# S5 columns moved forward in the projection order, with S5 products, block states and head means spread between projection chunks

**Trace summary.** How to read it: one execution, slowest core, us unless ns; L and a number is a source line. 1 busy time by engine, 2 the same in 40 slices (tenths; PEclk the granted TensorE clock), 3 DMA queues, 4 the chain that set the end, 5 groups by cost and what they waited for, 6 DMA issues and landing times.

```text
span 335.5 us, 7013 instructions
## 1 busy us (share of the span) xinstructions
PE 318.3 (95%) x2854; PEld 270.9 (81%) x2854; DVE 218.7 (65%) x493; ACT 100.8 (30%) x206; POOL 43.1 (13%) x81
## 2 busy tenths in 40 slices
PE   4999998999999999899999999999999999989991
PEld 3788887878888897788988888878888889878990
DVE  3489499956625984858659546674643588586644
ACT  5242200150430011495215500124222010169421
POOL 3004850006000000233000000000500000022000
PEclk9699999999999999999999999999999999999998
DMA  7988722232543522789936573232346162498803
GB/s 274 289 279 298 278 91 98 69 122 74 154 120 87 182 76 65 262 109 268 400 122 185 164 244 96 93 96 91 108 128 180 23 187 69 102 276 153 251 3 129
DMA packets 43601, 52.83 MB, mean 157 GB/s; under 512 B 21040, under 2 KB 22640, under 8 KB 43568
## 3 DMA queue, kind: packets, MB, share of 16 engines
q1 hardware_dynamic: 40400, 45.71, 43.6%
q0 software_dynamic: 1728, 6.29, 8.4%
q10 hardware_dynamic: 1440, 0.37, 0.5%
HBM read 47.31 MB, written 4.72 MB: 155 GB/s over the span
## 4 chain that ended last, share of the span: by engine, by line
PE 83%; DVE 6%; ACT 4%; DMA 4%; issue 1%; POOL 0%; DVEq 0%; POOLq 0%
PE pr L571 47%; PE pr L880 9%; PE pr L592 3%; DMA w_lo<-in_w_out 3%; PE wk L701 2%; PE pr L860 2%; PE wk L672 2%; PE wk L778 2%; DVE att L1445 1%; PE wk L716 1%; PE wk L705 1%; DMA parm<-in_par 1%; PE wk L654 1%; PE wk L770 1%; PE wk L629 1%; PE wk L641 1%
## 5 line engine op out<-in xcount | busy, mean ns | idle before, releaser
L571 PE MATMUL pr<-h,wring 128*128 128x264 f32 x736 | 171.6, 389 | 0.0
L571 PEld LDWEIGHTS pr<-h,wring 128*128 128x128 f32 x736 | 137.2, 190 | 25.0 <-issue 1.5
L880 PE MATMUL pr<-a_hi,w_hi 128*128 128x264 f32 x96 | 27.7, 289 | 0.6 <-DMA w_lo<-in_w_out 0.6
L880 PE MATMUL pr<-a_hi,w_lo 128*128 128x264 f32 x96 | 27.2, 283 | 0.0
L880 PE MATMUL pr<-a_lo,w_hi 128*128 128x264 f32 x96 | 27.2, 283 | 0.0
L1070 ACT ACTIVATE zs<-pr 128x264 f32<-128x264 f32 x16 | 6.2, 390 | 68.6 <-PE pr L571 65.7
L999 ACT ACTIVATE v<-pr 128x264 f32<-128x264 f32 x12 | 4.7, 388 | 47.3 <-PE pr L571 47.3
L880 PEld LDWEIGHTS pr<-a_hi,w_hi 128*128 128x128 f32 x96 | 18.1, 188 | 0.9 <-DVE x L1603 0.8
L1445 DVE COPY_PREDICATED att<-masks,wk 128x512 f32<-128x512 int32 x20 | 17.7, 954 | 1.0
L880 PEld LDWEIGHTS pr<-a_lo,w_hi 128*128 128x128 f32 x96 | 18.1, 188 | 0.1
L880 PEld LDWEIGHTS pr<-a_hi,w_lo 128*128 128x128 f32 x96 | 18.0, 188 | 0.0
(11 more groups left out here) (283 smaller groups left out, 504.4 us busy)
## 6 DMA issues: line engine op xcount, KB each, us to landing
wring<-in_w_in SPq DMA_DIRECT2D x100, 256.0 KB, 3.2
wring<-in_w_out SPq DMA_DIRECT2D x20, 256.0 KB, 4.3
w_hi<-in_w_out POOLq DMA_DIRECT2D x6, 512.0 KB, 6.1
w_lo<-in_w_out POOLq DMA_DIRECT2D x6, 512.0 KB, 6.8
x<-in_xt SPq DMA_DIRECT2D x2, 528.0 KB, 4.7
out_y<-h SPq DMA_DIRECT2D x4, 264.0 KB, 2.1
ss<-in_hg_in SPq DMA_DIRECT2D x2, 512.0 KB, 4.0
qm<-sample_values SPq DMA_DIRECT2D x8, 128.0 KB, 3.2
```

Source lines behind the costliest of these rows:

```text
L571: mm = nc.tensor.matmul(ring_bank(layer, i)[:, 0:TT], wring[:, slot, n, :], h[:, k, :], start=(k == 0), stop=(k == KT - 1))
L880: mm = nc.tensor.matmul(ring_bank(layer, i)[:, 0:TT], w[:, j % WSLOTS, n, :], a[:, k, :], start=(first and n == 0 and p == 0), stop=(not f ...
```

**Timings so far.**

| what | value |
|---|---|
| time, median of 3 | 336.71 us |
| profiled execution | 337.35 us, span 335.5 us |
| PE busy | 318.3 us (95%) |
| VectorE busy | 218.7 us (65%) |
| ScalarE busy | 100.8 us (30%) |
| chunk products, L571 | 171.6 us in 736 passes |
| share of the last chain: PE | 83% |
| granted TensorE clock | 1.00 of full speed from 84 us to 320 us |

**Task.**

```python
h = rmsnorm(x, p['norm_w'])
proj = einsum('bld,dn->bln', h, p['w_in'])          # 1024 -> about 3000 columns, split into 15 parts
# S5: u -> bb products -> complex scan over time -> c products + skip -> gelu -> glu gate
bu = einsum('blgc,gpc->blgp', uf, bb);  s = associative_scan(combine, (a, bu))
y = gelu(einsum('blgp,gcp->blgc', s_re, c_re) - einsum('blgp,gcp->blgc', s_im, c_im) + uf * d_skip)
y_s5 = y * sigmoid(y @ w_glu)
# HGRN2, GLA: gated linear attention with per-key decays;  RetNet: rotary q, k, retention, fixed decays
y_hg, y_gla = head_rmsnorm(o_hg), head_rmsnorm(o_gla)
y_ret = head_layernorm(o_ret)                        # subtracts the mean over a head first
mix = concatenate([y_s5 * silu(s5_z), y_hg * silu(hg_z), y_gla * silu(gla_z), y_ret * silu(ret_z)])
x = x + mix @ w_out
```

**Change tried.** The two S5 input chunks move from the 16th and 17th place to right behind the first value chunks, and the GLA value chunks move behind the rotary chunks. The S5 products (`s5_turn`, `s5_response`, `s5_inputs`) run behind chunks 13 and 14, the diagonal behind 15, the block states behind 16, and the two halves of `s5_outputs` behind 18 and 19. The transposes of the keys go to work banks 2 and 3 instead of all into bank 4. The gated, RetNet and sample outputs each run one or two chunks earlier, and the RetNet head means run ahead of the last chunk, with the order of the PSUM banks adjusted. ScalarE, VectorE and SyncE follow the new order; waits are exchanged to match.

```diff
-(C_F0, C_LR, C_F1, C_Q0, C_Q1, C_GQ, C_GK, C_I0, C_I1, C_GV0, C_GV1,
- C_RQ, C_RK, C_RV0, C_RV1, C_U0, C_U1) = range(NP)
+(C_F0, C_LR, C_F1, C_Q0, C_Q1, C_GQ, C_GK, C_I0, C_I1, C_U0, C_U1,
+ C_RQ, C_RK, C_GV0, C_GV1, C_RV0, C_RV1) = range(NP)
...
-        BANK_TURN = list(range(USES))
+        BANK_TURN = list(range(NCH - 1)) + [NCH, NCH + 1, NCH - 1] + list(range(NCH + 2, USES))
...
-                    if i == NCH - 3:
+                    if i == C_U1 + RING // 2:
                         u_to_rows(layer)
-                    if i == NCH - 1:
+                    if i == NCH - 5:
                         block_kernel(layer)
...
-            def turn(layer, r, tiles):
-
-                if r:
-                    pe.wait_ge(tr_evac, layer * 6 + r)
-                else:
-                    if layer:
-                        pe.wait_ge(o_ready, layer * 4)
+            def turn(layer, bank, tiles):
+
                 for n, t in enumerate(tiles):
-                    mm = nc.tensor.transpose(wk[:, 4, P * n:P * n + P], t, c("ident"))
+                    mm = nc.tensor.transpose(wk[:, bank, P * n:P * n + P], t, c("ident"))
                 mm.then_inc(tr_done, 1)
...
             def gated_outputs(layer, kind):
 
-                pe.wait_ge(s5v_used, layer + 1)
-                pe.wait_ge(lvl_used, layer * NL + NL)
+                pe.wait_ge(attr_ready, layer + 1)
                 pe.wait_ge(qh_ready, layer + 1)
-                pe.wait_ge(tr_evac, layer * 6 + 6)
...
-                    if i == C_GV1:
+                    if i == C_RK:
                         if layer == 0:
                             pe.wait_ge(cst_in[1], 16)
+                        if layer:
+                            pe.wait_ge(o_ready, layer * 4)
                         chunk_out(pe, layer, C_I1)
-                        turn(layer, 0, [v[:, t, P * b:P * b + P] for b in range(2) for t in range(2)])
-                    if i == C_RQ:
-                        chunk_out(pe, layer, C_GV1)
-                        turn(layer, 1, [v[:, 2 + t, P * b:P * b + P] for b in range(2) for t in range(2)])
-                    if i == C_RK:
+                        turn(layer, 4, [v[:, t, P * b:P * b + P] for b in range(2) for t in range(2)])
                         pe.wait_ge(op_ready, (layer + 1) * (NL + 1))
+                        pe.wait_ge(lvl_used, layer * NL + NL - 1)
                         turn(layer, 2, [k3[:, t, 0:P] for t in range(3)])
                         turn(layer, 3, [k3[:, t, P:TP] for t in range(3)])
+                    if i == C_GV0:
+                        s5_turn(layer)
+                        rotate(layer)
+                        s5_response(layer)
+                    if i == C_GV1:
+                        s5_inputs(layer)
                     if i == C_RV0:
-                        rotate(layer)
+                        chunk_out(pe, layer, C_GV1)
+                        pe.wait_ge(resp_read, layer + 1)
+                        turn(layer, 4, [v[:, 2 + t, P * b:P * b + P] for b in range(2) for t in range(2)])
                         diagonal(layer)
                     if i == C_RV1:
                         block_states(layer)
-                    if i == C_U0:
+                    if i == NP:
                         chunk_out(pe, layer, C_RV1)
+                        pe.wait_ge(tr_evac, layer * 6 + 4)
                         turn(layer, 4, [v[:, 4 + t, P * b:P * b + P] for b in range(2) for t in range(2)])
-                    if i == C_U1:
+                    if i == NP + 1:
+                        s5_outputs(layer, 0)
+                    if i == NP + 2:
+                        s5_outputs(layer, 1)
+                    if i == NP + 3:
+                        ret_scores(layer)
                         pe.wait_ge(rqm_ready, layer + 1)
-                        turn(layer, 5, [kd[:, P * b:P * b + P] for b in range(2)])
-                    if i == NP:
-                        ret_scores(layer)
-                    if i == NP + 1:
-                        s5_turn(layer)
-                        s5_response(layer)
-                    if i == NP + 2:
-                        s5_inputs(layer)
-                    if i == NCH - 3:
-                        s5_outputs(layer, 0)
+                        pe.wait_ge(y_evac, layer * 2 + 2)
+                        turn(layer, 4, [kd[:, P * b:P * b + P] for b in range(2)])
+                    if i == NP + 4:
                         gated_outputs(layer, 0)
-                        s5_outputs(layer, 1)
                         gated_outputs(layer, 1)
-                ret_outputs(layer)
-                sample_outputs(layer, 0)
-                sample_outputs(layer, 1)
+                        ret_outputs(layer)
+                    if i == NP + 5:
+                        sample_outputs(layer, 0)
+                        sample_outputs(layer, 1)
+                    if i == NP + 6:
+                        ret_means(layer)
                 project(layer, NCH - 1)
-                ret_means(layer)
                 head_norms(layer)
                 glu_gate(layer)
...
+                silu(layer, NP)
+                turned(layer, 4, 4, vt[:, :, 4:6, :])
+                silu(layer, NP + 1)
+                s5_evac(layer, 0)
+                silu(layer, NP + 2)
+                s5_evac(layer, 1)
+                silu(layer, NP + 3)
+                turned(layer, 5, 4, krt[:, :, :])
+                act.wait_ge(tin_ready, layer + 1)
+                step(fn(yt2, yt2, ACT.Tanh, scale=GELU_C), tanh_ready)
+                silu(layer, NP + 4)
+                act.wait_ge(yb_ready, layer + 1)
+                y_to_rows(act, layer, 1)
+                for i in range(NP + 5, NCH):
                     silu(layer, i)
-                    if i == NP + 1:
-                        act.wait_ge(angles_ready, layer + 1)
-                        sines(sinc, cosc)
-                        s5_turned(layer)
                 use_logs()
...
+                s5_chunk_angles(layer)
                 rotary(layer)
-                diagonal(layer)
-                carry(layer)
-                s5_chunk_angles(layer)
-                ret_decay(layer)
                 s5_within(layer)
                 s5_scan(layer)
+                diagonal(layer)
+                s5_scan_end(layer)
+                carry(layer)
+                s5_gelu(layer)
+                s5_gelu_end(layer)
+                ret_decay(layer)
                 sample_states(layer)
-                s5_gelu(layer)
                 gather_outputs(layer, 0)
-                s5_gelu_end(layer)
```

More of the change, by code:

```diff
@@ L62 @@
 GELU_A, GELU_C = 0.044715, 0.7978845608028654
-(C_F0, C_LR, C_F1, C_Q0, C_Q1, C_GQ, C_GK, C_I0, C_I1, C_GV0, C_GV1,
- C_RQ, C_RK, C_RV0, C_RV1, C_U0, C_U1) = range(NP)
-CHUNKS = [768, 2048, 896, 512, 640, 1536, 1664, 1024, 1152, 1792, 1920, 2320, 2448, 2576, 2704, 0, 128,
+(C_F0, C_LR, C_F1, C_Q0, C_Q1, C_GQ, C_GK, C_I0, C_I1, C_U0, C_U1,
+ C_RQ, C_RK, C_GV0, C_GV1, C_RV0, C_RV1) = range(NP)
+CHUNKS = [768, 2048, 896, 512, 640, 1536, 1664, 1024, 1152, 0, 128, 2320, 2448, 1792, 1920, 2576, 2704,
           256, 384, 1280, 1408, 2064, 2192, 2832, 2960]
@@ L295, in build @@
             sem(n) for n in ("dve_step", "h_ready", "t_ready", "ls_ready", "tree_ready", "op_ready", "lvl_used"))
-        lb_ready, ph_ready, tab_ready, resp_ready, s5v_used, s_ready, qk_ready = (
-            sem(n) for n in ("lb_ready", "ph_ready", "tab_ready", "resp_ready", "s5v_used", "s_ready", "qk_ready"))
+        lb_ready, ph_ready, tab_ready, resp_read, resp_ready, s5v_used, s_ready, qk_ready = (
+            sem(n) for n in ("lb_ready", "ph_ready", "tab_ready", "resp_read", "resp_ready", "s5v_used", "s_ready", "qk_ready"))
         s3_ready, rqm_ready, attr_ready, ss_ready, tin_ready = (
@@ L521, in _ @@
                         sp.dma_start(wg, w_glu[layer]).then_inc(wg_in, 16)
[L522 to L525, removed]
+                    if i == NCH - 1:
                         sp.wait_ge(vs_out, 16 * (layer + 1))
@@ L529, in _ @@
                             sample_values(layer, kind)
+                for i in range(KT):
+                    if not PLAIN <= i < PLAIN + BY_DMA:
+                        chunk(w_out[layer, i])
                     if i == 3:
@@ L623, in s5_turn @@
                 pe.wait_ge(bb_ready, layer + 1)
-                pe.wait_ge(attr_ready, layer + 1)
+                pe.wait_ge(lvl_used, layer * NL + NL)
                 for n, src in enumerate((bb_re, bb_im)):
@@ L635, in s5_response @@
                 pe.wait_ge(ca_ready, layer + 1)
-                pe.wait_ge(tr_evac, layer * 6 + 6)
+                pe.wait_ge(tr_evac, layer * 6 + 1)
                 for s in range(S5T):
@@ L648, in s5_inputs @@
                 pe.wait_ge(gtr_evac, layer * 2 + 2)
+                pe.wait_ge(r2_used, layer + 1)
                 for n in range(2):
@@ L662, in s5_outputs @@
                     pe.wait_ge(tmat_in, 16 * 8 * (layer + 1))
```

(40 more changed lines are left out.)

**After the run.** About level: a run takes 0.3% more time than it did.

The changed kernel takes 337.31 us (median of 20 runs, 336.47 to 338.17), the kernel before in the same series 336.11 us (20 runs, 335.42 to 337.11). The ratio is 1.003, with an interval of 1.0021 to 1.0039: slower by 0.7 to 1.3 us.

| | before | after |
|---|---|---|
| median of 20 runs | 336.11 us | 337.31 us |
| profiled execution, span | 335.5 us | 334.7 us |
| PE busy | 318.3 us | 317.2 us |
| passes on PE | 2854 | 2854 |

The account below looks back on a forecast made before the run. The prediction took TensorE's program order as the bound. Its terms, -1.2 - 0.6 + 1.9 + 0.3, summed to +0.4 us, and it forecast 337.0 us, range 335.0 to 339.2.

Parts of the forecast that it names:

- no change within 0.3%: Whole kernel: time stays within 0.3% of the kernel before; chance 0.45, against faster 0.25 and slower 0.30.
- only idle time can be won or lost: TensorE, busy 95% of the span: the change alters none of its products, so only its waits can change.
- The two means moved ahead of the last chunk: Before the fourth head norm: 0.94 us of means leaves the window idle, wait 0.9 to about 1.8 us per layer, +1.9 us.
- Key transposes with banks of their own: Key transposes, which go through one bank and wait for its evacuation: separate banks should remove that wait, -1.2 us.
- Earlier outputs relieve the split weight: Layer 0: outputs releasing GpSimd's weight loads come a chunk or more earlier, probably removing the split-weight wait, -0.6 us.
- The path from RetNet scores over the decay product on VectorE to the gated outputs: Through the tanh, covered by one chunk: may add 0.2 us per layer, entered in the sum as +0.3 us.
- The way that the prediction named to 339.5 us: VectorE comes late for gated outputs and means, uncovered by any chunk: a microsecond per layer more; strongest way to slower.
- The spread of the other products: Work spread over the chunks: most of it saves nothing, because there was no idle time before it; no size given.

**Why the prediction was right in its sum and wrong in four of its terms.**

The prediction said 337.0 us, from 335.0 to 339.2, with no change within 0.3% as the likeliest case. Measured were 337.31 us and a ratio of 1.003 (1.0021 to 1.0039), slower, just at that bound. That the time came so near is in part luck. The forecast stood on a median of 3 runs of the kernel before, 336.71 us, where 20 runs gave 336.11 us; the forecast change of +0.4 us compares with 1.2 us by the medians of the same series. And of the five terms only one, the means, had the right size; the errors of the others cancel in large part. The sum itself is also loose: 336.71 and 0.4 are 337.1, and the path that may cost 0.2 us per layer stands in it as 0.3 us for both.

The premise that only idle time can be won or lost failed too: the same passes took longer in the new order, by 0.3 us per layer, as the last term below shows.

**The main cause of the slower time is that the RetNet head means were moved ahead of the last chunk.** Behind the last chunk TensorE waits for ScalarE in any case: SiLU 0.39, table load 1.28, the negated copy of a weight 1.06 and the first logarithm 0.29 us, and then the fourth head norm can go, 3.1 us behind the chunk's end in every trace. Before, the two means filled 0.89 us of that window. Moved ahead of the chunk they lengthen the way to it, and the window has 0.89 us more of idle time: 1.79 instead of 0.90 us in each layer. With only the means put back, the changed kernel took 335.48 instead of 337.2 us and was faster than the kernel before (ratio 0.9966, 0.9952 to 0.9979); the chunk's end came 0.90 and 0.88 us earlier in the two layers, and the norm still came 3.1 us behind it.

Term by term:

- *The two means moved ahead of the last chunk, forecast +1.9 us.* Right in mechanism and size: 0.90 + 0.88 = 1.8 us by the traces, 1.7 us by the medians.
- *Key transposes with banks of their own, forecast -1.2 us.* Right in mechanism, too small. In the kernel before with this alone changed, the six transposes fell from 1.44 to 0.66 us, the two chunk stretches (layer 0 from the low-rank product, layer 1 from its start, each up to the last chunk's end) by 0.83 and 0.81 us, and the time by a ratio of 0.9956 (0.9935 to 0.9976). The step that failed was to take the idle time ahead of the waiting instruction as the price. Ahead of the wait three transposes show 0.49 us of busy time, where six in a row took 0.66 us from the chunk's end to the next chunk, 0.33 us for three. By an estimate from these rows, most of the other 0.2 us per layer is thus the end of the first group, which counts as busy.
- *Earlier outputs relieve the split weight, forecast -0.6 us.* The thought was that the branch outputs release GpSimd's loads of these weights, so that earlier outputs end the wait. This step failed. The loads of the high parts did come about 10 us earlier, but the wait is for a low part, and the chain of waits leads it back to GpSimd's DMA behind ScalarE's negated copies. Those stand in the chain behind the last chunk: in all six traces the DMA for the third low part was issued 10.7 us behind that chunk's end, whether the outputs came early or not. GpSimd only idled longer ahead of its first low part, 15.5 instead of 5.3 us. With the means put back and the outputs as early as in the changed kernel, the wait was 0.7 us. In the changed kernel it was absent in one trace, with 0.5 us for a residual addition in its place, and 0.3 us in the other; from the last chunk to layer 1 it took 31.75 and 31.62 us against 31.92 and 32.00, about 0.3 us less. That lies in the DMA's way to its landing: 8.95 us in the second trace of the changed kernel and 9.1 at most in the first, against 9.24 to 9.38 us in the four traces with the means behind the last chunk. Why it landed sooner is open.
- *The path from RetNet scores over the decay product on VectorE to the gated outputs, forecast +0.3 us.* It did not come to a wait, and this term was nothing. VectorE had its row of scan, carry, gelu and decay product done in time, with nothing to spare. The timeline of the changed kernel, layer 0, VectorE:

```profile
113.61 0.76 DVE L1548 SCALAR_TENSOR_TENSOR lev<-lev 128x576 f32<-128x576 f32 x1 [4.12 <-ACT lev L1136]
114.29 1.22 DVE L1498 TENSOR_TENSOR gates<-wk,cs 128x1024 f32<-128x1024 f32 x1
115.42 0.68 DVE L1499 TENSOR_TENSOR gates<-wk,cs 128x512 f32<-128x512 f32 x1
```

  The decay product ended at 116.10 us, and the chunk above it at 116.15 us. The way that the prediction named to 339.5 us, a VectorE that comes late for these outputs, stayed away by 0.05 us in this trace.
- *The spread of the other products, forecast 0.* This step failed too: it has a small price. The changed kernel with the means put back differs from the kernel before with only the key transposes changed by all the rest of the new order, and its chunk stretches are longer by 0.27 us (121.53 against 121.26) and 0.29 us (125.09 against 124.80). The rows show where this lies. A chunk that follows products of 128x128 tiles takes 3.56 us, whether these are another chunk, transposes or the means (3.57). A chunk that follows products of tiles with 64 rows or columns or fewer takes 3.76 us. Before, three chunks ran in a row for 10.88 us; now they have halves of the S5 outputs (64x64 tiles) between them. The chains of waits of the two kernels in layer 0, before first:

```profile
104.90 2.15 PE wk L654 x64
107.05 10.88 PE pr L571 x48
117.93 1.65 PE wk L672 x48
```

  After:

```profile
96.34 3.56 PE pr L571 x16
99.91 1.65 PE wk L674 x48
101.55 3.76 PE pr L571 x16
105.31 1.65 PE wk L674 x48
106.96 3.76 PE pr L571 x16
```

  Summed by line over layer 0, between the two kernels compared, the chunks took 0.40 us more, the rotary product of 128x128 tiles 0.20 us more (1.09 us behind S5 products, 0.89 behind a chunk), the transposes 0.16 us less and the products of the gated outputs 0.17 us less. Together that is the 0.27 us: three more returns to 128x128 tiles make 0.60 us, 0.33 us come back in the other places, and none of it is a wait. The Trainium skill, page "TensorEngine Tiling (Array Packing)", section "Key Properties", says that a change of the tiling mode drains TensorE. The rows fit that; the drain itself is not seen in them.

Together: -1.6 (transposes) + 1.8 (means) + 0.6 (spread) - 0.3 (split weight) = +0.5 us by the traces, where the forecast was -1.2 + 1.9 + 0.3 - 0.6 = +0.4 us. The traces from the mark, the start of the low-rank product in layer 0, say 0.3 to 0.5 us, the medians 1.2 us (interval 0.7 to 1.3) in one series and 0.7 us (ratio 1.0024, 1.0012 to 1.0035) in the other. Some tenths of the medians' difference thus stay open. They lie in no stretch behind the mark; the start ahead of it varies by more than that between executions, and no run here shows whether the new order changes it.

**What to carry to other kernels.**

Before moving work off the place behind the last large product, ask what the engine does there: if it waits for a chain on another engine that starts with that product, work in the window is free and the same work ahead of it costs its full length. Spreading small products between large ones gains only where there was a wait; without one, each return from small tiles to 128x128 tiles has a small price, 0.2 us here. A wait for an evacuation costs the whole detour, from the last useful instruction to the next, and this is read from the chain and not from the wait view alone.

**What the runs showed of the hardware.**

- The start of this program varies with the same instructions: it took 15.07, 15.74 and 16.03 us up to the low-rank product in three traces whose programs are the same up to there. The first 12 passes took 4.59 us in one trace of the changed kernel and 5.37 us in the other, 5.61 and 5.62 us in two traces of the kernel before. There TensorE had been idle for 4.4 and 4.6 us, then was busy without a gap from 9 us on; the granted clock was 0.50 (1.2 GHz) from 8 to 14 us and 1.00 (2.4 GHz) from 15 us. In layer 1 eight such passes took 1.78 us at a granted clock of 1.00, 0.22 us each, against 0.47 us each in that start. In the traces of the changed kernel the records show 1.00 there, while the passes took 0.38 and 0.45 us each on average. A span of one profiled execution can therefore have the wrong sign for a change of 1 us: here it was 0.8 us shorter for a kernel that is 0.7 to 1.3 us slower. Stretches counted from a mark behind the start repeated within 0.15 us.
- A table load took 1.28 us with the next copy 0.02 us behind it.
- A chunk of 16 passes took 3.56 us behind products of 128x128 tiles and 3.76 us behind products of smaller tiles, without any wait in between.
